# A two-layer attention and pooling encoder on one core: the rotation's swapped product in two buffers, the pooling weights split ahead of k's rotation, the query means by threes

## The chip, the core and the metric

The kernel is one program on one core of a Trainium2 chip. TensorE (PE) multiplies, VectorE (DVE) and ScalarE (ACT) and GpSimd (POOL) do the elementwise work, and SyncE's queue (SP) starts the loads. The metric is device microseconds for one launch, lower is better; a comparison uses medians over several runs.

## What is computed

512 tokens of width 1024 with 16 learned tokens ahead of them (528 rows) go through two layers. Each layer has an attention half and a gated MLP half. Cut to what matters here:

```python
xn = rms_norm(h, attn_norm_g[l])
q, k, v, u = jnp.split(xn @ w_in[l], splits, axis=-1)
q = apply_rope(rms_norm(q, q_norm_g[l]), cos, sin) * q_scale      # 8 heads of 64
k = apply_rope(rms_norm(k, k_norm_g[l]), cos, sin)                # 2 heads of 64
attn = sliding_sink_attention(q, k, v, sinks[l])                  # chunks of 64, window 2 chunks
pool = multiscale_pool(u, w_pool[l], pool_scale[l])               # trailing means of 2, 4, 8, 16
h = h + jnp.concatenate([attn, pool], axis=-1) @ w_out[l]
xn = rms_norm(h, ffn_norm_g[l])
h = h + (gelu(causal_dwconv(xn @ w_gate[l])) * (xn @ w_up[l])) @ w_down[l]
# apply_rope: concatenate([x1 * c - x2 * s, x2 * c + x1 * s])
```

## The kernel before, in words

Everything stands transposed: features on the 128 partitions, the 528 tokens along the row. Each float32 product is made of three passes in a reduced format: weights and activations are split into a high part (`w_hi`, `x_hi`, by ACT) and a low part (`w_lo`, `x_lo`, by DVE), and PE adds hi·hi, hi·lo and lo·hi. A load of 256 weight columns is a "unit"; units alternate between two buffers. `split_hi(unit)` is one ACT copy of 128x2048 (line 409), `split_lo(unit)` one DVE subtraction of the same size (line 420). Unit 3 (`U_U23`) holds the pooling branch's columns 2 and 3, unit 4 (`U_U01`) its columns 0 and 1.

Each engine runs a list that is written out by hand, in order; semaphores join the lists. There is no scheduler. Ahead of the softmax blocks of a layer PE computes k, v, q0 to q3 (each 8 rows of 6 matmuls of 264 tokens, line 567), then:

- `q_means(kv)` (line 676): nine matmuls with two moving columns each that give the mean squares of the query heads. The profile records each as two. They need the squares that ACT wrote (`q_squares`, lines 1204 and 1205) and go to the same PSUM slot that `scores(1)` takes later.
- `u3_rows(a, b)`: rows a to b of the tile u3, the last column group of the pooling branch, which needs both parts of unit 3.
- `fill(a, b)`: half rows (three matmuls) of the other pooling tiles, laid between the attention steps.
- `scores(b)`, `probs_T(b)`, `heads(b)`: the attention of block b, nine blocks.

The rotation has a pass per tile in the order q0, k, q1, q2, q3. For each: DVE multiplies by the sine into `sine` (which lies in `v_T`; `sine_part`, lines 1579 and 1582), ACT copies it with the 32-row quarters swapped into `rot_s` (`shift`, four copies, line 1221), POOL multiplies by the cosine into `rot_c` (lines 1073 and 1078) and adds the two into `q_rot` (lines 1082 and 1083). For k, DVE does the addition (line 1617) and writes `k_dup`. There is one `rot_s`, so `shift(n)` waits until tile n-1 has been added.

ACT also copies the keys into windows (`k_win`, lines 1282 and 1286), turns the means into roots (`q_rms`, line 1212), and does the exponentials (`exps`, line 1297). DVE takes the reciprocal of the roots (`q_scales`, line 1635), the row maxima (lines 1670 to 1675) and the division by the sums. POOL makes the running sums of the pooling branch (`group`, line 1096), which DVE turns into `pooled` (line 1589).

## Time and profile before

| | us |
|---|---|
| median of 3 runs | 1064.39 |
| the three runs | 1064.53, 1064.39, 1061.08 |
| the profiled execution, whole | 1060.28 |
| its span, first to last instruction | 1057.7 |
| TensorE's mean granted clock in it | 0.995 of full |

Of the span PE is busy 98%, DVE 65%, ACT 44% and POOL 10%. A row of the timeline gives an instruction's start in us from the span's beginning, its duration in us, engine, line, operation, what it writes and reads, shapes, and how many were merged; a bracket at the end says how long the engine had been idle and who released it. Layer 0's attention half lies at about 30 to 125 us, layer 1's at about 553 to 650 us.

### The profile page before, as it was taken

To read this page: it belongs to the slowest core of one execution; us is meant where nothing else is said; L and a number is where in the kernel's file an instruction comes from. 1 tells how busy PE (TensorE), PEld (TensorE's weight loads), DVE (VectorE), ACT (ScalarE), POOL (GpSimd) and SP (SyncE) were. 2 spreads that over 40 slices of the span, in tenths; PEclk is the share of its full clock that TensorE was granted. 3 is DMA by queue.
4 is the path that set the end of the run, shared out by engine and by line. 5 is a ranking of instruction groups with operands and counts; after the bars stand their busy time and mean duration, and the time that the engine had idled before them with its cause. 6 is when DMAs were issued, how large, how long until landed. Compare 5 with 4: busy or idle time off the path is not lost.

```text
span 1057.7 us, 18708 instructions
## 1 busy us (share of the span) xinstructions
PE 1037.7 (98%) x7880; PEld 991.9 (94%) x7880; DVE 686.5 (65%) x1018; ACT 464.1 (44%) x706; POOL 104.1 (10%) x108
## 2 busy tenths in 40 slices
PE   7999999999999999999999999999999999999998
PEld 7988999999999999999999989999989999899987
DVE  6678644569945599455546794556697566975452
ACT  6886534434423343223348773453343233432322
POOL 1253000110001100010003510000000000000000
PEclk9999999999999999999999899999999999999999
DMA  7211232222333222322231203223223332233212
GB/s 235 81 50 41 90 111 81 81 82 79 106 100 115 81 81 80 120 81 90 93 98 41 90 2 120 80 84 116 80 73 120 90 117 81 71 122 90 98 60 79
DMA packets 94106, 94.94 MB, mean 90 GB/s; under 512 B 3424, under 2 KB 92856, under 8 KB 94024
## 3 DMA queue, kind: packets, MB, share of 16 engines
q1 hardware_dynamic: 93456, 93.58, 27.7%
q8 instruction: 62, 1.02, 0.4%
q10 hardware_dynamic: 312, 0.18, 0.1%
q14 instruction: 20, 0.16, 0.0%
q0 software_dynamic: 256, 0.01, 0.0%
HBM read 91.65 MB, written 2.10 MB: 89 GB/s over the span
## 4 chain that ended last, share of the span: by engine, by line
PE 84%; DVE 8%; ACT 5%; issue 2%; DMA 1%; POOL 0%; SPq 0%; DVEq 0%; ACTq 0%; POOLq 0%
PE slot L567 65%; PE slot L951 12%; PE slot L769 2%; ACT rot_s L1221 2%; PE slot L801 1%; PE slot L616 1%; PE slot L1011 1%; PE slot L829 1%; PE slot L836 1%; DVE ms_work L1607 1%; DVE h L1912 1%; DMA x_in<-in_x 1%; PE slot L818 0%; DVE m_op_lo L1876 0%; ACT w_hi L409 0%
## 5 line engine op out<-in xcount | busy, mean ns | idle before, releaser
L567 PE MATMUL slot<-x_hi,w_hi 128*128 128x264 f32 (+2 forms) x1516 | 354.9, 301 | 3.4 <-DVE w_lo L420 3.0
L567 PE MATMUL slot<-x_lo,w_hi 128*128 128x264 f32 (+2 forms) x1516 | 351.5, 299 | 0.0
L567 PE MATMUL slot<-x_hi,w_lo 128*128 128x264 f32 (+2 forms) x1516 | 351.1, 298 | 0.0
L567 PEld LDWEIGHTS slot<-x_hi,w_hi 128*128 128x128 f32 x1516 | 247.3, 190 | 15.0 <-issue 3.9
L567 PEld LDWEIGHTS slot<-x_hi,w_lo 128*128 128x128 f32 x1516 | 245.9, 190 | 7.5
L567 PEld LDWEIGHTS slot<-x_lo,w_hi 128*128 128x128 f32 x1516 | 246.0, 190 | 7.3
L420 DVE TENSOR_TENSOR w_lo<-raw,w_hi 128x2048 fp32r<-128x2048 f32 (+2 forms) x68 | 154.3, 2270 | 91.6 <-ACT w_hi L409 91.6
L409 ACT ACTIVATE w_hi<-raw 128x2048 fp32r<-128x2048 f32 (+2 forms) x68 | 123.9, 1822 | 150.8 <-PE slot L567 95.8
L1115 POOL TENSOR_TENSOR work<-work 128x528 f32<-128x528 f32 (+1 forms) x32 | 41.9, 1308 | 707.1 <-DVE work L1836 348.6
L1394 ACT ACTIVATE work<-gate,par_all 128x528 f32<-128x528 f32 (+1 forms) x44 | 31.9, 731 | 134.8 <-DVE gate L1563 67.8
L951 PE MATMUL slot<-m_op_hi,w_hi 128*128 128x264 f32 (+1 forms) x256 | 73.7, 288 | 1.3 <-DVE h L1912 0.8
L951 PE MATMUL slot<-m_op_lo,w_hi 128*128 128x264 f32 (+1 forms) x256 | 72.7, 284 | 1.2 <-DVE m_op_lo L1876 1.2
L951 PE MATMUL slot<-m_op_hi,w_lo 128*128 128x264 f32 (+1 forms) x256 | 72.3, 283 | 0.0
L1912 DVE TENSOR_TENSOR h<-slot,h 128x264 f32<-128x264 f32 (+1 forms) x128 | 53.1, 425 | 20.5 <-PE slot L951 17.8
L1400 ACT ACTIVATE work<-work,par_all 128x528 f32<-128x528 f32 (+1 forms) x44 | 31.8, 730 | 78.4 <-DVE work L1827 78.4
L447 ACT ACTIVATE w_hi<-w_sum 128x1024 fp32r<-128x1024 f32 x32 | 33.8, 1057 | 53.3 <-DVE w_sum L1894 38.2
L951 PE MATMUL slot<-m_op_hi,w_ext_hi 128*128 128x264 f32 (+1 forms) x192 | 53.9, 282 | 0.0
L951 PE MATMUL slot<-m_op_hi,w_ext_lo 128*128 128x264 f32 (+1 forms) x192 | 53.8, 282 | 0.0
L951 PE MATMUL slot<-m_op_lo,w_ext_hi 128*128 128x264 f32 (+1 forms) x192 | 53.4, 282 | 0.0
L951 PEld LDWEIGHTS slot<-m_op_hi,w_hi 128*128 128x128 f32 x256 | 48.1, 188 | 3.4 <-issue 2.7
L951 PEld LDWEIGHTS slot<-m_op_lo,w_hi 128*128 128x128 f32 x256 | 48.1, 188 | 2.0 <-DVE m_op_lo L1876 2.0
L951 PEld LDWEIGHTS slot<-m_op_hi,w_lo 128*128 128x128 f32 x256 | 48.1, 188 | 0.0
(209 smaller groups left out, 1663.2 us busy)
## 6 DMA issues: line engine op xcount, KB each, us to landing
raw<-in_w_gate SPq DMA_DIRECT2D x44, 512.0 KB, 4.8
raw<-in_w_up SPq DMA_DIRECT2D x44, 512.0 KB, 4.4
raw<-in_w_down SPq DMA_DIRECT2D x32, 512.0 KB, 4.5
raw<-in_w_in SPq DMA_DIRECT2D x19, 512.0 KB, 4.9
raw<-in_w_out SPq DMA_DIRECT2D x16, 512.0 KB, 4.0
raw<-in_w_down SPq DMA_DIRECT2D x16, 384.0 KB, 3.8
x_in<-in_x SPq DMA_DIRECT2D x4, 512.0 KB, 6.9
out<-y_out SPq DMA_DIRECT2D x4, 256.0 KB, 2.3
```

Source lines behind the costliest of these rows:

```text
L409: ins = nc.scalar.activation(w_hi[s][:, a:b], raw[s][:, a:b], ACT.Copy)
L420: ins = nc.vector.tensor_tensor(w_lo[s][:, a:b], raw[s][:, a:b], w_hi[s][:, a:b].bitcast(f32), ALU.subtract)
L447: nc.scalar.activation(dst, src, ACT.Copy).then_inc(opnd_hi[n], 1)
L567: ins = nc.tensor.matmul(out_part, w[ws][:, r, cols], a[:, k, tokens], start=first and n == 0 and w is w_hi and a is a_hi, stop=end and w ...
L616: ins = nc.tensor.matmul(slot[s][:, half, 0:HALF], w[0][:, k, col:col + P], a[:, k, half * HALF:(half + 1) * HALF], start=k == 0 and n == ...
L769: ins = nc.tensor.matmul(slot[s][:, half, 0:n], w[unit % 2][:, k, t * P:(t + 1) * P], a[:, k, t0 + half * n:t0 + (half + 1) * n], start=k ...
L951: ins = nc.tensor.matmul(dst, part[s][w][:, wn, kk], m_op[a][:, m, kk, 0:width], start=first and kk == kks[0] and n == 0 and name in ("P1" ...
L1115: nc.gpsimd.tensor_tensor(up[c][:, t0:], up[c][:, t0:], conv[c][:, t0:], ALU.mult)\
L1221: ins = nc.scalar.activation(rot_s[to:to + 32], sine[fr:fr + 32], ACT.Copy)
L1394: nc.scalar.activation(conv[c][:, t0:], gate[c][:, 2 + t0:], ACT.Copy, scale=par[:, tap:tap + 1])\
L1400: nc.scalar.activation(conv[c][:, t0:], conv[c][:, t0:], ACT.Gelu, bias=par[:, bias:bias + 1])\
L1912: nc.vector.tensor_tensor(rows, bank, rows, ALU.add).then_inc(h_added, 1)
```

## The change

1. `rot_s` becomes a list of two buffers; the second is `sumsq`, which is idle at that time. Tile n uses buffer n % 2 (k and q2 the second), so `shift(n)` waits for tile n-2 to be added in place of tile n-1. `rot_c` and `sine` stay single.
2. Unit 3 is split earlier: ACT does `split_hi(3)` between `shift(0)` and `shift(1)`, DVE does `split_lo(3)` and then q1's sine product ahead of k's additions.
3. ACT's later order: `shift(3)` ahead of `q_squares(2)`; `q_rms(0)` and `shift(4)` ahead of `q_squares(3)` and `split_hi(4)`; the key windows move from behind `shift(2)` to behind `split_hi(4)`.
4. PE's `q_means(0)` is cut in three pieces of three blocks, each behind one row of u3; `q_means(1)` likewise between half rows of `fill`. No arithmetic is added or left out.

```diff
-            rot_s = sb(sc, "rot_s", [P, L])
+            rot_s = [sb(sc, "rot_s", [P, L]), sumsq]
...
-                q_means(0)
-                u3_rows(0, 6)
+                u3_rows(0, 1)
+                q_means(0, 0, 3)
+                u3_rows(1, 2)
+                q_means(0, 3, 6)
+                u3_rows(2, 3)
+                q_means(0, 6, 9)
+                u3_rows(3, 7)
                 fill(0, 2)
-                u3_rows(6, 7)
-                fill(2, 3)
                 u3_rows(7, 8)
-                fill(3, 6)
-                q_means(1)
+                fill(2, 4)
+                q_means(1, 0, 3)
+                fill(4, 5)
+                q_means(1, 3, 6)
+                fill(5, 6)
+                q_means(1, 6, 9)
                 scores(0)
...
                     act.wait_ge(sine_ready, l * 5 + (n + 1))
-                    if n > 0:
-                        act.wait_ge(*rotated_before(l, n))
+                    if n > 1:
+                        act.wait_ge(*rotated_before(l, n - 1))
...
                 q_squares(0)
                 shift(0)
+                split_hi(act, l, 3)
                 shift(1)
                 q_squares(1)
-                split_hi(act, l, 3)
                 shift(2)
...
+                shift(3)
                 q_squares(2)
-                shift(3)
+                q_rms(0)
+                shift(4)
                 q_squares(3)
                 split_hi(act, l, U_U01)
-                q_rms(0)
-                shift(4)
+                key_windows()
                 q_rms(1)
...
                 q_tile(1)
+                split_lo(dve, l, 3)
+                sine_part(2)
                 dve.wait_ge(rotc_ready, l + 1)
                 dve.wait_ge(rots_ready, l * 5 + 2)
```

ACT's list in layer 0 ahead of the first exponentials, as it was (`w_hi` 128x2048 is a unit's high part, `rot_s` the swapped product, `q_scale` the roots):

```order
L1221 ACTIVATE rot_s<-v_T 32x528 x4
L1282 ACTIVATE k_win<-k_dup 128x7x16
L1286 ACTIVATE k_win<-k_dup 128x7x128
...
L1205 ACTIVATE head_sq<-head 128x8x64
L1221 ACTIVATE rot_s<-v_T 32x528 x4
...
L409 ACTIVATE w_hi<-raw 128x2048
L1212 ACTIVATE q_scale<-slot,eps 128x18
L1221 ACTIVATE rot_s<-v_T 32x528 x4
L1212 ACTIVATE q_scale<-slot,eps 128x18
L1297 ACT_TABLE_LOAD
```

The same stretch now, `sumsq` being the second buffer:

```order
L1231 ACTIVATE rot_s<-v_T 32x528 x4
L1231 ACTIVATE sumsq<-v_T 32x528 x4
...
L1215 ACTIVATE head_sq<-head 128x8x64
L1222 ACTIVATE q_scale<-slot,eps 128x18
L1231 ACTIVATE rot_s<-v_T 32x528 x4
...
L409 ACTIVATE w_hi<-raw 128x2048
L1293 ACTIVATE k_win<-k_dup 128x7x16
L1297 ACTIVATE k_win<-k_dup 128x7x128
...
L1222 ACTIVATE q_scale<-slot,eps 128x18
L1309 ACT_TABLE_LOAD
```

The key windows stood behind the third swap and stand now behind unit 4's high part; both remaining swaps stand ahead of that part.

DVE's list around k's additions in layer 0, as it was (`w_lo` is a unit's low part, `v_T` the sine product):

```order
L1563 TENSOR_TENSOR head<-slot,rinv 128x528
L1617 TENSOR_TENSOR k_dup<-rot_c,rot_s 64x528 x4
L1582 TENSOR_TENSOR v_T<-head,sq 128x528
L420 TENSOR_TENSOR w_lo<-raw,w_hi 128x2048
L1563 TENSOR_TENSOR head<-slot,rinv 128x528
```

and now:

```order
L1576 TENSOR_TENSOR head<-slot,rinv 128x528
L420 TENSOR_TENSOR w_lo<-raw,w_hi 128x2048
L1595 TENSOR_TENSOR v_T<-head,sq 128x528
L1632 TENSOR_TENSOR k_dup<-rot_c,sumsq 64x528
L1632 TENSOR_TENSOR k_dup<-rot_c,sumsq 64x528 x3
L1576 TENSOR_TENSOR head<-slot,rinv 128x528
```

Unit 3's low part and q1's sine product moved ahead of the four additions.

## Rows read from the trace of the kernel before

**Rows 1.** The page, part 1: busy time, share of the span, instructions

```profile
PE 1037.7 (98%) x7880; PEld 991.9 (94%) x7880; DVE 686.5 (65%) x1018; ACT 464.1 (44%) x706; POOL 104.1 (10%) x108
```

**Rows 2.** Who waited for whom, PE: us in total, times, longest us

```profile
PE slot L567 <- DVE w_lo L420: 3.0, 3, 1.2
...
PE slot L829 <- DVE probs_meta L1698: 0.9, 3, 0.4
```

**Rows 3.** The timeline of PE, layer 0: start us, duration us

```profile
54.51 2.06 PE L676 MATMUL slot<-cst,head_sq 128*128 128x2 f32 x18
57.77 0.48 PE L567 MATMUL slot<-x_hi,w_hi 128*128 128x264 f32 x2 [1.19 <-DVE w_lo L420]
...
69.71 0.62 PE L801 MATMUL slot<-k_dup,q_rot 64*128 64x16 f32 x8 [0.26 <-POOL q_rot L1083]
...
81.71 0.68 PE L829 MATMUL slot<-probs_meta,v_meta 128*128 128x128 f32 x4
```

**Rows 4.** Busy us (instructions) of PE, PEld, DVE, ACT, POOL by stretch, then PEclk

```profile
54.50:70.00 15.50, 14.05 (x110) 13.94 (x108) 10.32 (x9) 13.62 (x24) 10.00 (x10) 0.89 0.10 26
592.00:602.00 10.00, 9.76 (x75) 8.86 (x75) 7.95 (x23) 6.65 (x26) 5.13 (x6) 0.83 0.32 107
70.00:80.00 10.00, 9.59 (x85) 8.66 (x85) 9.26 (x28) 7.89 (x32) 4.27 (x5) 1.00 0.28 95
100.00:110.00 10.00, 8.62 (x71) 7.24 (x70) 9.17 (x26) 8.42 (x23) 1.28 (x2) 1.00 0.00 1
```

**Rows 5.** The timeline of PE, layer 1

```profile
580.65 0.48 PE L567 MATMUL slot<-x_hi,w_hi 128*128 128x264 f32 x2 [1.20 <-DVE w_lo L420]
...
605.62 0.68 PE L829 MATMUL slot<-probs_meta,v_meta 128*128 128x128 f32 x4 [0.44 <-DVE probs_meta L1698]
```

**Rows 6.** The timeline of ACT, layer 0

```profile
48.00 2.61 ACT L1221 ACTIVATE rot_s<-v_T 32x528 f32<-32x528 f32 x4 [3.12 <-DVE v_T L1579]
...
51.32 1.90 ACT L409 ACTIVATE w_hi<-raw 128x2048 fp32r<-128x2048 f32 x1
...
56.96 0.30 ACT L1282 ACTIVATE k_win<-k_dup 128x112 f32<-128x112 f32 x1
...
59.03 0.24 ACT L1204 ACTIVATE head_sq<-head 128x64 f32<-128x64 f32 x1
...
63.14 1.90 ACT L409 ACTIVATE w_hi<-raw 128x2048 fp32r<-128x2048 f32 x1
```

**Rows 7.** The timeline of DVE, layer 0

```profile
40.28 2.28 DVE L420 TENSOR_TENSOR w_lo<-raw,w_hi 128x2048 fp32r<-128x2048 f32 x1
...
50.71 2.86 DVE L1617 TENSOR_TENSOR k_dup<-rot_c,rot_s 64x528 f32<-64x528 f32 x4 [2.13 <-ACT rot_s L1221]
...
54.22 3.40 DVE L420 TENSOR_TENSOR w_lo<-raw,w_hi 128x2048 fp32r<-128x2048 f32 x1
...
58.34 1.27 DVE L1582 TENSOR_TENSOR v_T<-head,sq 128x528 f32<-128x528 f32 x1
...
65.14 3.02 DVE L420 TENSOR_TENSOR w_lo<-raw,w_hi 128x2048 fp32r<-128x2048 f32 x1 [1.76 <-ACT w_hi L409]
68.08 0.69 DVE L1563 TENSOR_TENSOR u_sb<-slot,rinv 128x528 f32<-128x528 f32 x1
69.86 0.38 DVE L1635 RECIPROCAL q_scale<-q_scale 128x36 f32<-128x36 f32 x1 [1.09 <-ACT q_scale L1212]
...
70.69 1.05 DVE L1672 TENSOR_TENSOR nmax<-nmax,q_scale 128x4 f32<-128x4 f32 x1
...
75.15 0.70 DVE L1589 SCALAR_TENSOR_TENSOR pooled<-run_a,u_sb 128x528 f32<-128x528 f32 x1
```

**Rows 8.** The timeline of POOL, layer 0

```profile
57.77 1.29 POOL L1083 TENSOR_TENSOR q_rot<-rot_c,rot_s 128x512 f32<-128x512 f32 x1
...
64.68 1.33 POOL L1078 TENSOR_TENSOR rot_c<-head,sq 128x528 f32<-128x528 f32 x1
...
69.53 1.06 POOL L1096 TENSOR_TENSOR run_b<-u_sb 128x528 f32<-128x528 f32 x1
```

More of the change, by code:

```diff
@@ L669, in project, with q_means @@
                     dense(s, unit % 2, c * P, eight, x_hi, x_lo, ready=ready).then_inc(filled[s], 1)
-                def q_means(kv):
-                    s = open_slot(f"qn{kv}", l)
-                    pe.wait_ge(headsq_ready, l * 5 + (2 * kv + 3))
-                    for b in range(NB):
+                def q_means(kv, b0, b1):
+                    s = ps.slot(f"qn{kv}")
+                    if b0 == 0:
+                        open_slot(f"qn{kv}", l)
+                        pe.wait_ge(headsq_ready, l * 5 + (2 * kv + 3))
+                    for b in range(b0, b1):
                         ins = nc.tensor.matmul(slot[s][:, 0, 2 * b:2 * b + 2], head_sq[:, b, :],
                                                cst[:, C_BLK:C_BLK + P:HEAD_DIM], start=True, stop=True)
-                    ins.then_inc(filled[s], 1)
+                    if b1 == NB:
+                        ins.then_inc(filled[s], 1)
                 if l > 0:
@@ L1080, in rotated @@
                     kv, cols = j // 2, slice(j % 2 * CHUNK, (j % 2 + 1) * CHUNK)
-                    chunks = [r[:, N_META:].rearrange("p (b q) -> p b q", q=CHUNK) for r in (rot_c, rot_s)]
-                    nc.gpsimd.tensor_tensor(q_rot[:, kv, 0, cols], rot_c[:, 0:CHUNK], rot_s[:, 0:CHUNK], ALU.add)
+                    chunks = [r[:, N_META:].rearrange("p (b q) -> p b q", q=CHUNK) for r in (rot_c, rot_s[n % 2])]
+                    nc.gpsimd.tensor_tensor(q_rot[:, kv, 0, cols], rot_c[:, 0:CHUNK], rot_s[n % 2][:, 0:CHUNK], ALU.add)
                     nc.gpsimd.tensor_tensor(q_rot[:, kv, 1:, cols], *chunks, ALU.add).then_inc(q_ready, 1)
@@ L1217, in shift @@
                     act.wait_ge(sine_ready, l * 5 + (n + 1))
-                    if n > 0:
-                        act.wait_ge(*rotated_before(l, n))
+                    if n > 1:
+                        act.wait_ge(*rotated_before(l, n - 1))
                     for to, fr in ((0, 32), (32, 0), (64, 96), (96, 64)):
-                        ins = nc.scalar.activation(rot_s[to:to + 32], sine[fr:fr + 32], ACT.Copy)
+                        ins = nc.scalar.activation(rot_s[n % 2][to:to + 32], sine[fr:fr + 32], ACT.Copy)
                     ins.then_inc(rots_ready, 1)
@@ L1274, in _, with key_windows @@
                 shift(0)
+                split_hi(act, l, 3)
                 shift(1)
                 q_squares(1)
-                split_hi(act, l, 3)
                 shift(2)
-                act.wait_ge(k_ready, l + 1)
-                for kv in range(N_KV_HEADS):
-                    nc.scalar.activation(k_win[:, kv, :, 0:N_META],
-                                         k_dup[:, kv, 0:N_META].unsqueeze(1).broadcast_to([P, NWIN, N_META]), ACT.Copy)
-                    keys = k_dup[:, kv, N_META:]
-                    windows = bass.AP(keys.tensor, keys.offset, [list(keys.ap[0]), [CHUNK, NWIN], [1, 2 * CHUNK]])
-                    ins = nc.scalar.activation(k_win[:, kv, :, N_META:], windows, ACT.Copy)
-                ins.then_inc(kwin_ready, 1)
+                def key_windows():
+                    act.wait_ge(k_ready, l + 1)
+                    for kv in range(N_KV_HEADS):
+                        nc.scalar.activation(k_win[:, kv, :, 0:N_META],
+                                             k_dup[:, kv, 0:N_META].unsqueeze(1).broadcast_to([P, NWIN, N_META]), ACT.Copy)
+                        keys = k_dup[:, kv, N_META:]
+                        windows = bass.AP(keys.tensor, keys.offset, [list(keys.ap[0]), [CHUNK, NWIN], [1, 2 * CHUNK]])
+                        ins = nc.scalar.activation(k_win[:, kv, :, N_META:], windows, ACT.Copy)
+                    ins.then_inc(kwin_ready, 1)
                 def exps(b):
@@ L1617, in _ @@
                         ins = nc.vector.tensor_tensor(k_dup[half * HEAD_DIM:(half + 1) * HEAD_DIM, kv],
-                                                      rot_c[src], rot_s[src], ALU.add)
+                                                      rot_c[src], rot_s[1][src], ALU.add)
                 ins.then_inc(k_ready, 1)
-                sine_part(2)
-                split_lo(dve, l, 3)
                 for j in (2, 3):
```

## The prediction

> **What bounds the kernel now.** The page's first part comes first: PE is busy 98% of the span [rows 1], so time can be won only where PE waits or runs slow. The table of waits shows little to win: 3.0 us in three waits for a unit's low part, 0.9 us for DVE's copy of the probabilities [rows 2]. PE's timeline puts two of the three at one place, once per layer: after the nine small matmuls of `q_means(0)` (2.06 us) PE waits 1.19 us in layer 0 [rows 3] and 1.20 us in layer 1 [rows 5] for unit 3. In the table by stretches the granted clock is 0.89 of full from 54.5 to 70 us: part of the stretch ran at 1.2 in place of 2.4 GHz. That costs (1 - 0.89) x 15.5 = 1.7 us. Layer 1 has the same fall behind its wait, and a further one at 592 to 602 us, (1 - 0.83) x 10 = 1.7 us [rows 4]. What PE had done before the clock fell is: the two-column matmuls and the wait. Behind `scores(0)` the reader should look at DVE: 9.26 of 10 us busy from 70 to 80 us and 9.17 from 100 to 110, where PE has only 8.62 [rows 4]. There PE and DVE take turns in releasing each other, and whoever starts late keeps the whole attention half late.
>
> So there are two questions: how much earlier does PE reach `scores(0)`, and how much earlier does DVE start its softmax work. The later of the two is what the kernel gains. I work both in layer 0's times.
>
> **PE's side.** The low part of unit 3: ACT sat idle 3.12 us ahead of 48.00 [rows 6], and the high part (1.90) now goes there, done by 46.8. DVE, free at 48.6 in its 2.13 us of idleness [rows 7], subtracts for 2.28 us (the row at 40.28, undisturbed [rows 7]); k's cosine product on POOL holds it up for some 0.6 us, so 51.4. PE asks at 54.51 [rows 3]: 3.1 us to spare, wait gone, 1.2 us. The clock: each piece of three means is a third of 2.06, 0.69 us, and a row of u3 stands between them. A row costs 0.72: from 54.51 to 69.71 there are 15.20 us [rows 3], less 2 x 2.06, two waits (1.19 and 0.26) and 1.7 of clock, over 11 rows' worth of work. No stretch of near idleness as long as before (2.06 + 1.19) is left, so I take the first fall as gone: 1.7 us. The wait of 0.26 for POOL's last rotation [rows 3] goes too, see below. Against this stand four more changes between small and large matmuls. No row prices one; PE was granted 10 us and busy 9.59 in the stretch with some eight such changes [rows 4], so at most 0.05 each by that and nothing below, 0.15 at most if each also exposes a weight load; I take 0.12, 0.5 us. Sum: 1.2 + 1.7 + 0.3 - 0.5 = **2.7 us earlier** at `scores(0)`, 67.0.
>
> A rule of the Trainium skill speaks against the splitting. TensorE: Matmul & The Clock Gate, Part 1, says that the slow state is the default, that activity lifts it and idleness brings it back; by it small matmuls would be activity, the 1.19 us wait alone would have cost the clock, and spacing the means would be worth nothing. The trace bears this out poorly: the second fall in layer 1 follows the small matmuls of `q_means(1)` with no long wait near it. By the rule the sum would lose nothing but the price of the four changes, since the wait goes in any case.
>
> **DVE's side.** Here the moved work is late instead of early. k's four additions stood at 50.71 [rows 7]. They now follow the subtraction (51.4) and q1's sine product (0.65): 52.0 to 54.9, 1.3 us later. POOL may take q1 only then (`rot_c` is single): cosine product 1.33 [rows 8], done 56.2. DVE's sine product of q2 waits for it; such a pair excludes each other, as the row at 58.34 shows: 1.27 us in place of 0.65, up to the end of POOL's 57.77 + 1.29 [rows 7, 8]. So sine 56.9, POOL's additions (0.32 + 1.29) 58.5. ACT's swap of q2 is a 2.61 us piece [rows 6]: 59.5. It no longer waits for q1's addition, which is what the second buffer buys. Then the squares of q2 and the first roots, 1.0 us, to 60.5; q3's sine is there at 60.5; swap of q3 to 63.1; squares of q3 0.7: unit 4's high part starts at **63.8**, against 63.14 before [rows 6]. It ends at 65.7. POOL's last additions end at 65.0 in place of 69.5 (its row of 1.06 at 69.53 is the next piece of work [rows 8]), so `scores(0)` no longer waits for them, and POOL is out of DVE's way: the subtraction of unit 4 needs 2.28 in place of 3.02 and ends at 68.0, against 68.1 before. The scaling of u3 (0.69) ends at 68.6, as before. The two delays and the gain cancel.
>
> What comes earlier is the last step. Before, the reciprocal of the roots at 69.86 had waited 1.09 us for ACT, which waited for PE's `q_means(1)` [rows 7]. Now the means are there by 67.0; ACT does the key windows first (56.96 to 59.03, 2.1 us [rows 6]), 65.7 to 67.8, and the root by 68.0. The windows are thus hidden under DVE's subtraction; without that cover they would be on the path. The reciprocal starts at 68.65, **1.2 us earlier**. POOL's running sums start at 68.7 in place of 69.53 and collide with DVE's small operations as before (1.05 us for one of 0.16 [rows 7]); the pooled tile moves from 75.15 [rows 7] to about 74.0. DVE then has no hole of its own up to 81.3, so PE's `heads(0)` at 81.71 [rows 3] moves by 1.15 and not by 2.7: the other 1.5 us are given back as waits of PE at `probs_T(0)`, `scores(3)` and the first pooling map. **Layer 0: -1.15 us.**
>
> **Layer 1.** From the end of the wait for unit 3 to `heads(0)` it is 81.71 - 57.77 = 23.94 us in layer 0 and 605.62 - 580.65 = 24.97 in layer 1 [rows 3, 5]. The 1.03 more is what layer 1's second fall of the clock cost after slack. If the clock falls again there, PE has 1.5 us of lead to absorb its 1.7; if it does not, the same. So layer 1 comes out like layer 0's new time: -1.15 - 1.03 = **-2.2 us**. Behind `heads(0)` nothing changes, up to the places where DVE lets PE go.
>
> **Sum.** -1.15 - 2.2 = -3.35 on the profiled 1060.28: 1056.9. The profiled execution is 4.1 us below the median, near the lowest of the three. I know of no reason for that gap to change, so the forecast on the median's scale is 1064.39 - 3.35 = **1061.0 us**. Bounds of the unknown parts: if one small DVE operation misses its gap between two of POOL's, 0.4 less per layer; if DVE has slack that I don't see, up to PE's 2.7 per layer.
>
> **The rivals.**
> - *PE keeps its whole lead* (DVE's start doesn't matter). 2.7 + 2.7 + 1.03 = 6.4, and 0.5 for a spared fall: 1057.5. For it: PE is busy 98% and its waits are small [rows 1, 2]. Against: DVE is over 90% busy exactly there [rows 4], and the 0.44 us wait at 605.62 [rows 5] shows it already binding.
> - *DVE starts no earlier.* The root or unit 4's high part comes 1.2 us later than I put it (one swap waiting for a POOL turn). Layer 0 gains nothing, layer 1 the 1.03: about 1063.3.
> - *The clock falls all the same* during the half-dense stretch, which is longer than before, and again at `scores(0)`. Then PE has 2.7 - 1.7 - 1.7 = -0.7 in layer 0 less what the old waits hid, and -0.9 us in layer 1: near -0.6 in all, 1063.8. The second fall in layer 1 speaks for it. The same page of the Trainium skill says that the activity monitor runs free of the kernel's start, so a fall may come in one run and not the next; no row of one execution shows that.
> - *Slower.* POOL and DVE exclude each other on `rot_c`'s and `sine`'s products; my chain lets DVE go first when both wait, at 56.2 and 59.9 us. If POOL takes both turns, each puts one addition pair (1.6 us) ahead of the sine, and everything behind it: unit 4's high part 67.0, the windows end 71.0, the reciprocal at 71.3 in place of 69.86. The point of decision is a start of that high part after 65.0; at 67.0 it is +1.45 in layer 0, +0.4 in layer 1: 1066.2. For it: k's rotation is certainly 1.3 us later. Against: the sine product asks first in both cases. SBUF — State Buffer in the Trainium skill, Who interferes with whom, says that issue order decides who blocks, which favours DVE; no row here has both waiting at once.
> - *The early split isn't early*, because unit 3's data has not come: its load would have to land later than 44.9 us; it is not in any wait, and the wait before was for DVE, not for a load [rows 2]. Then the 1.2 us stay on PE, which has 1.5 us of lead over DVE: no change to the sum. I give it no chance of its own.
>
> **How the numbers follow.** Forecast 0.45; PE's whole lead 0.10; no earlier start 0.22; clock falls 0.13; slower 0.08; the rest is spread. The range takes in the first four with their bounds: 1057.0 to 1064.3. What this kernel's measurement can tell from no change is about 0.3%, 3.2 us. My forecast of 3.35 lies just across it, so its 0.45 is split 0.3 and 0.15; with PE's whole lead and part of the rest that is faster 0.44; within 0.3% 0.49; slower 0.07.
>
> **What the profile after would show.** Right: no wait of PE for a unit's low part behind q3; full clock from 54.5 to 66 us; `scores(0)` near 67 us; unit 4's high part near 63.8; the reciprocal near 68.7; new PE waits of some 1.5 us between 72 and 82 us for DVE's or ACT's probabilities; `heads(0)` near 80.5 in layer 0. Wrong: if `heads(0)` moves by as much as `scores(0)`, DVE wasn't the bound; if the reciprocal stands at 69.9 or later, the rotation chain was longer than I worked out; if the clock is below 1 behind the interleaved means, the activity was still too thin.

## The result, and the profile after

| | before | after |
|---|---|---|
| median, us | 1061.12 (10 runs, 1058.91 to 1064.53) | 1055.83 (10 runs, 1055.25 to 1057.68) |
| profiled execution, whole | 1060.28 | 1057.14 |
| its span | 1057.7 | 1054.3 |
| mean granted clock in it | 0.995 | 0.997 |

The ratio is 0.9949, 95% interval 0.9934 to 0.9964: faster by 0.5%, some 5.4 us. The forecast was 1061.0 with a range of 1057.0 to 1064.3. The median measured lies 1.2 us below the range. Three executions among the experiments took two to four times as long as all others (one of `e_old_act_order`, its profiled one, one of `e_before_filled` and one of the kernel before beside them) and are left out of every figure. The ten runs of the kernel before contain the three that the prediction had; with seven more its median is 3.3 us lower, 1061.12 in place of 1064.39.

Yet between the two *profiled* executions the spans differ by 3.4 us, which is the 3.35 of the sum almost to the digit. So two questions stand: is that agreement real, term by term, and where do the other 2 us come from?

The page after, part 1, and the table of PE's waits, to be held against [rows 1, 2]:

```profile
PE 1037.6 (98%) x7880; PEld 991.5 (94%) x7880; DVE 683.7 (65%) x1018; ACT 464.3 (44%) x706; POOL 102.6 (10%) x108
```

```profile
PE slot L567 <- DVE pool_lo L1608: 1.3, 2, 0.6
...
PE slot L567 <- DVE w_lo L420: 0.6, 1, 0.6
...
PE slot L832 <- DVE probs_meta L1711: 0.5, 2, 0.2
```

PE's busy time is the same to 0.1 us. Of the three waits for a unit's low part one is left; in the place of the other two stand two of 0.6 us for `pool_lo`, the low part of the pooled tile, at the first pooling map.

PE's timeline after, layer 0 and then the same place of layer 1. In this execution the prologue, which the change does not touch, ran later: ACT and DVE waited at 16.4 us for the transposed input, and from there on everything up to the end of q3 stands 0.5 us later. So 0.5 has to be taken off layer 0's times before they are held against [rows 3]:

```profile
55.76 0.72 PE L678 MATMUL slot<-cst,head_sq 128*128 128x2 f32 x6
57.17 0.72 PE L678 MATMUL slot<-cst,head_sq 128*128 128x2 f32 x6
...
64.36 0.80 PE L678 MATMUL slot<-cst,head_sq 128*128 128x2 f32 x6
...
67.17 0.62 PE L804 MATMUL slot<-k_dup,q_rot 64*128 64x16 f32 x8
...
69.03 1.15 PE L804 MATMUL slot<-k_dup,q_rot 64*128 64x80 f32 x8
...
80.14 0.36 PE L567 MATMUL slot<-pool_hi,w_hi 128*128 128x264 f32 x1 [0.63 <-DVE pool_lo L1608]
...
80.68 0.57 PE L832 MATMUL slot<-probs_meta,v_meta 128*128 128x128 f32 x3
...
601.57 0.36 PE L567 MATMUL slot<-pool_hi,w_hi 128*128 128x264 f32 x1 [0.64 <-DVE pool_lo L1608]
602.11 0.68 PE L832 MATMUL slot<-probs_meta,v_meta 128*128 128x128 f32 x4
```

`scores(0)` starts at 67.17 - 0.5 = 66.7 (forecast 67.0) and waits for nothing. A shared start makes the comparison cleaner: the end of q3, which is where the first means stood before (54.51) and where the row of u3 ahead of them stands now (55.03). From there to `heads(0)` it was 27.20 us in layer 0 and 28.24 in layer 1; it is 25.65 and 25.66. I call this the **q3 interval**; it is 1.55 and 2.58 us shorter, where 1.15 and 2.2 had been forecast.

The stretches after, busy us of PE, PEld, DVE, ACT and POOL and then PE's clock, for [rows 4]:

```profile
54.50:70.00 15.50, 15.50 (x130) 15.16 (x128) 7.97 (x11) 12.75 (x21) 10.24 (x10) 0.94 0.07 16
70.00:80.00 10.00, 9.46 (x72) 8.37 (x70) 9.48 (x28) 7.81 (x35) 4.38 (x6) 0.92 0.38 128
577.00:592.00 15.00, 15.00 (x126) 14.65 (x126) 6.88 (x11) 12.33 (x21) 10.45 (x11) 0.95 0.06 18
592.00:602.00 10.00, 9.34 (x70) 8.33 (x69) 9.51 (x27) 8.20 (x37) 4.46 (x5) 0.91 0.38 131
```

The clock still falls, once per layer, now behind `scores(0)` (`scores(1)` at 69.03 takes 1.15 us, against 0.68 for the same matmuls at 71.19 in the kernel before, at full clock): 0.06 x 15.5 + 0.08 x 10 = 1.7 us' worth in layer 0. And yet the interval is shorter than before. PE is busy 15.50 of 15.50 us ahead of it, and DVE 9.48 of 10 behind it.

ACT, DVE and POOL after, layer 0, for [rows 6 to 8]:

```profile
45.42 1.92 ACT L409 ACTIVATE w_hi<-raw 128x2048 fp32r<-128x2048 f32 x1
...
57.20 2.60 ACT L1231 ACTIVATE sumsq<-v_T 32x528 f32<-32x528 f32 x4 [2.12 <-DVE v_T L1595]
60.52 0.26 ACT L1222 ACTIVATE q_scale<-slot,eps 128x18 f32<-128x18 f32 x1
60.80 2.61 ACT L1231 ACTIVATE rot_s<-v_T 32x528 f32<-32x528 f32 x4
64.12 1.89 ACT L409 ACTIVATE w_hi<-raw 128x2048 fp32r<-128x2048 f32 x1
...
67.97 0.26 ACT L1222 ACTIVATE q_scale<-slot,eps 128x18 f32<-128x18 f32 x1
```

```profile
49.03 2.80 DVE L420 TENSOR_TENSOR w_lo<-raw,w_hi 128x2048 fp32r<-128x2048 f32 x1
...
52.37 2.85 DVE L1632 TENSOR_TENSOR k_dup<-rot_c,sumsq 64x528 f32<-64x528 f32 x4
...
56.06 1.11 DVE L1595 TENSOR_TENSOR v_T<-head,sq 128x528 f32<-128x528 f32 x1
...
66.11 2.29 DVE L420 TENSOR_TENSOR w_lo<-raw,w_hi 128x2048 fp32r<-128x2048 f32 x1 [5.35 <-ACT w_hi L409]
68.32 0.70 DVE L1576 TENSOR_TENSOR u_sb<-slot,rinv 128x528 f32<-128x528 f32 x1
68.94 0.37 DVE L1648 RECIPROCAL q_scale<-q_scale 128x36 f32<-128x36 f32 x1
...
74.33 0.70 DVE L1602 SCALAR_TENSOR_TENSOR pooled<-run_a,u_sb 128x528 f32<-128x528 f32 x1
```

```profile
63.83 1.28 POOL L1093 TENSOR_TENSOR q_rot<-rot_c,rot_s 128x512 f32<-128x512 f32 x1
...
69.10 1.07 POOL L1106 TENSOR_TENSOR run_b<-u_sb 128x528 f32<-128x528 f32 x1 [3.99 <-DVE u_sb L1576]
```

With 0.5 taken off, the chain stands where the working put it: k's additions at 51.9 (forecast 52.0), unit 4's high part at 63.6 (63.8), its low part done at 67.9 (68.0), the reciprocal at 68.4 (68.65, and 69.86 before), `pooled` at 73.8 (74.0). The subtraction of unit 4 takes 2.29 us with POOL out of the way, in place of 3.02, as forecast from the row at 40.28. q2's sine product took 1.11 beside POOL's cosine product (forecast 1.27).

### The profile page after: what moved, and what is told of

The parts are those of the page before. It is cut to its first block, busy times and chain, and to the rows that moved or that the text cites. A ratio compares the mean times of both kernels' runs of the same rounds, so it can differ in the third digit from the quotient of the medians.

```text
span 1054.3 us, 18706 instructions
## 1 busy us (share of the span) xinstructions
PE 1037.6 (98%) x7880; PEld 991.5 (94%) x7880; DVE 683.7 (65%) x1018; ACT 464.3 (44%) x706; POOL 102.6 (10%) x108
## 4 chain that ended last, share of the span: by engine, by line
PE 83%; DVE 9%; ACT 4%; issue 2%; DMA 1%; SPq 0%; DVEq 0%; ACTq 0%
PE slot L567 64%; PE slot L961 11%; PE slot L772 2%; PE slot L616 1%; DVE w_lo L420 1%; PE slot L1021 1%; ACT sumsq L1231 1%; DMA x_in<-in_x 1%; DVE h L1925 1%; PE slot L832 1%; PE slot L839 1%; DVE ms_work L1620 1%; PE slot L804 1%; DVE k_dup L1632 1%; DVE nmax L1683 1%
## 5 line engine op out<-in xcount | busy, mean ns | idle before, releaser
L420 DVE TENSOR_TENSOR w_lo<-raw,w_hi 128x2048 fp32r<-128x2048 f32 (+2 forms) x68 | 151.7, 2230 | 98.8 <-ACT w_hi L409 98.8
L961 PE MATMUL slot<-m_op_hi,w_hi 128*128 128x264 f32 (+1 forms) x256 | 73.8, 288 | 1.2 <-DVE h L1925 0.8
L961 PE MATMUL slot<-m_op_hi,w_lo 128*128 128x264 f32 (+1 forms) x256 | 72.3, 282 | 0.0
```

Of the source, the lines that this page charges most:

```text
L420: ins = nc.vector.tensor_tensor(w_lo[s][:, a:b], raw[s][:, a:b], w_hi[s][:, a:b].bitcast(f32), ALU.subtract)
L961: ins = nc.tensor.matmul(dst, part[s][w][:, wn, kk], m_op[a][:, m, kk, 0:width], start=first and kk == kks[0] and n == 0 and name in ("P1" ...
```

## The experiments

Two theories were put against each other at first. **Theory D**: DVE's start of the softmax work sets the attention half, and PE's lead is given back. **Theory P**: PE's arrival and its clock set it. Both speak of the kernel after first of all. A third, **theory F**, came out of the first runs: the falls of the clock are what costs the kernel before its 1 to 2 us more than the profiled pair shows. Every row of the tables was measured in five rounds, beside the kernel before on the same chip; the ratio is to that. The last column is the q3 interval in layer 0 and layer 1 of the profiled execution.

### Parts alone, and the same kernel again

| | median (range), us | ratio [95%] | q3 interval |
|---|---|---|---|
| c_before, the kernel before unchanged | 1060.22 (1059.65 to 1062.33) | 1.0001 [0.9988, 1.0014] | 28.19, 27.40 |
| e_no_spacing | 1056.70 (1055.43 to 1058.67) | 0.9966 [0.9954, 0.9978] | 25.63, 25.60 |
| e_split_only | 1063.73 (1062.79 to 1065.68) | 1.0038 [1.0026, 1.0050] | 29.35, 29.64 |
| e_buffers_only | 1061.84 (1059.32 to 1064.70) | 1.0012 [0.9999, 1.0025] | 28.23, 27.48 |

> The kernel before once more, for the span and the granted clock of each of its runs. If the falls of the clock that come in some runs and not in others make its spread of 5.6 us (1058.9 to 1064.5), its longer runs show the lower clock: one fall more (1.7 us lost) is about 0.0016 of mean clock less, so from 0.998 to 0.992 the span would grow by some 4 to 6 us. If the spread comes from the loads at the start, the clock and the span are unrelated. Ratio to the kernel before: 1.000.

c_before shows what an unchanged kernel does: the q3 interval is 28.19 and 27.40 us where the profile before had 27.20 and 28.24. The second fall of the clock stood in layer 1 there and stands in layer 0 here (granted clock 0.83 from 70 to 80 us). So a fall behind `scores(0)` costs the kernel before some 0.8 to 1.0 us (28.24 - 27.40 and 28.19 - 27.20), as the prediction said of layer 1, but **it isn't bound to a layer**. A fall ahead of `scores(0)` costs far less. In c_before's layer 1 the first fall was deeper than in the profile before (0.77 against 0.89 from 577 to 592 us) and `scores(0)` came 0.7 us later behind q3 (15.89 us in place of 15.21), without a wait; `heads(0)` still came 27.40 us behind q3, 0.20 more than the 27.20 of layer 0 before.

Its eleven spans reach from 1057.1 to 1060.4 us. The expectation had asked more of them: a clock between 0.998 and 0.992 that orders the spans. The clocks were 0.992 to 0.995, and of the four longest spans (1059.2 to 1060.4) three had 0.994, as had two of the shortest five (1057.7). Over all 88 runs of the kernel before whose spans are on record the two go together only in part: 30 runs with 0.995 have spans of 1057.0 to 1058.4, 17 with 0.992 have 1058.8 to 1061.1, but 37 with 0.994 reach from 1057.5 to 1061.4, and three with 0.993 lie at 1056.9 to 1057.6. Where a fall comes matters beside how much clock it takes.

e_no_spacing is the kernel after with the means whole and at their old places:

```diff
-                u3_rows(0, 1)
-                q_means(0, 0, 3)
...
+                q_means(0, 0, 9)
+                u3_rows(0, 6)
...
+                q_means(1, 0, 9)
                 scores(0)
```

> The changed kernel with the query means whole again, at their old places: early split and two buffers stay. Theory D (the start of DVE's softmax work sets the attention half, PE has 1.5 us of lead over it): the wait for unit 3 stays gone, the clock falls once in each layer, PE loses 1.7 - 0.5 = 1.2 us per layer, most of it out of its lead: 0 to 1 us slower than the changed kernel in all, 1056 to 1057. Theory P (PE's own time sets it): 2.4 us slower, 1058.2, and more if the clock falls a second time.

The q3 intervals are those of the kernel after. The cutting of the means is not what shortens them. Nor is it what keeps the clock up ahead of `scores(0)`, though the expectation had a fall behind the whole means. PE's timeline in layer 0:

```profile
54.85 2.06 PE L678 MATMUL slot<-cst,head_sq 128*128 128x2 f32 x18
56.77 0.49 PE L567 MATMUL slot<-x_hi,w_hi 128*128 128x264 f32 x2
...
66.89 0.62 PE L804 MATMUL slot<-k_dup,q_rot 64*128 64x16 f32 x8
```

The granted clock from 54.85 to 66.89 us is 1.00, and in layer 1 from 576.39 to 588.44 too. The same 2.06 us of small matmuls with the wait of 1.19 us behind them had 0.89 before. So the wait, and not the means alone, went with the first fall; the early split of unit 3 removes it, and the spacing adds nothing there. `scores(0)` starts 12.04 us behind the end of q3, with the spacing 12.14.

Its runs scatter more, though: the spans are 1053.2 to 1055.8 with the median at 1054.6, against 1053.1 to 1053.9 in thirteen of the fifteen runs of the kernel after (ten of the result, five of c_after). At the median that would be 1 us for the spacing, but the runs are of different chips and the intervals of the ratios overlap, so it isn't shown.

e_split_only takes the early split of unit 3 alone into the kernel before:

```diff
                 shift(0)
+                split_hi(act, l, 3)
                 shift(1)
                 q_squares(1)
-                split_hi(act, l, 3)
...
                 q_tile(1)
+                split_lo(dve, l, 3)
+                sine_part(2)
```

> The kernel before with nothing but unit 3's split and q1's sine product ahead of k's additions. Theory D: the wait of 1.2 us is gone on PE, but k's additions come 1.3 us later and the single rotation buffer passes that on to every later tile, so that scores(0) waits for POOL in its place and DVE starts later: 0 to 1.5 us slower than the kernel before, 1061 to 1062.6. Theory P: 2.4 us faster, 1058.7.

It is slower, though the wait that it was to take away is gone. PE's timeline of this kernel in layer 0 shows what came in its place:

```profile
65.29 2.17 PE L676 MATMUL slot<-cst,head_sq 128*128 128x2 f32 x18 [0.99 <-ACT q_scale L1212]
...
69.71 1.04 PE L801 MATMUL slot<-k_dup,q_rot 64*128 64x16 f32 x8 [2.25 <-POOL q_rot L1083]
```

`scores(0)` stands at 69.71 as before, but now behind 2.25 us of waiting for the last rotated tile, and it runs at half speed (1.04 us in place of 0.62). k's additions were put off, so the rotation ended no earlier.

e_buffers_only gives the kernel before the two buffers and nothing else:

```diff
-            rot_s = sb(sc, "rot_s", [P, L])
+            rot_s = [sb(sc, "rot_s", [P, L]), sumsq]
...
-                    if n > 0:
-                        act.wait_ge(*rotated_before(l, n))
+                    if n > 1:
+                        act.wait_ge(*rotated_before(l, n - 1))
```

> The kernel before with nothing but the second buffer for the swapped product. In the profile before no swap waited for the addition of the tile ahead of it as its last wait (each waited for its sine product or for ACT's own queue), so 0 us by both theories, 1061.1; if the buffer alone frees the chain, up to 1 us faster.

Nothing: ACT's old order puts other work ahead of the swaps, so a free buffer isn't used.

### How much lead does PE have?

| | median (range), us | ratio [95%] | q3 interval |
|---|---|---|---|
| e_pe_late8 | 1055.45 (1055.17 to 1055.96) | 0.9958 [0.9946, 0.9969] | 25.65, 25.66 |
| e_pe_late16 | 1055.12 (1054.99 to 1058.81) | 0.9965 [0.9951, 0.9978] | 25.66, 28.46 |
| e_dve_less | 1055.25 (1054.38 to 1057.77) | 0.9961 [0.9949, 0.9973] | 25.36, 25.33 |
| e_u3_first | 1053.99 (1053.47 to 1054.38) | 0.9942 [0.9929, 0.9955] | 24.19, 25.12 |

e_pe_late8 puts eight needless matmuls of 264 columns, 0.97 us, on PE between q3 and `scores(0)` of the kernel after in each layer, and e_pe_late16 sixteen, 1.94 us:

```diff
                 u3_rows(3, 7)
+                open_slot("u2a", l)
+                pe.wait_ge(evac[3], ps.before("heads0", l))
+                for n in range(8):
+                    nc.tensor.matmul(area[4], w_hi[1][:, 0, 0:P], x_hi[:, 0, 0:HALF], start=True, stop=True)
                 fill(0, 2)
```

> The changed kernel with 8 matmuls of 264 columns more on PE ahead of the second query means in each layer (they write a PSUM area that is overwritten right behind), 0.97 us per layer. Theory D (DVE's start sets the attention half and PE waits for it): at most 0.7 us slower in all. Theory P (PE's time sets it): 1.9 us slower.

> The same with 16 matmuls, 1.94 us per layer. Theory D: PE's lead of 0.6 (with a fall of the clock) to 1.5 us is used up, the rest shows: 1 to 2.7 us slower. Theory P: 3.9 us slower.

Eight cost nothing: `scores(0)` starts 13.03 us behind the end of q3 in layer 0, 0.9 later than in the kernel after, and `heads(0)` stands where it stood. In the profiled execution the clock is full (1.00) in both stretches of layer 0, and the interval is 25.65: the same as in the kernel after, whose clock fell there by 1.7 us' worth. **In the kernel after neither a fall nor a microsecond of extra work on PE moves `heads(0)`.** That refutes theory P; that it is DVE's start which binds is tested by e_u3_first below. Sixteen cost nothing either where the clock holds (layer 0, 25.66, clock 1.00 to 80 us), so PE's lead is at least 1.9 us; but they leave none for a fall: four runs have spans of 1053.2 and 1053.3 us (clock 0.998 to 1.0), two have 1056.4 and 1057.0 (0.997). The stretch of the profiled one, layer 1, clock 0.73 and DVE down to 7.70 us busy:

```profile
592.00:602.00 10.00, 10.00 (x68) 9.02 (x67) 7.70 (x22) 5.89 (x27) 3.27 (x4) 0.73 0.24 82
```

e_dve_less takes work from DVE in the middle of the softmax, e_u3_first lets it start earlier, by turning two lines of its list:

```diff
+                scaled("u3", u_sb[:, 0, PAD:])
                 split_lo(dve, l, U_U01)
-                scaled("u3", u_sb[:, 0, PAD:])
```

> The changed kernel where DVE computes the low part of the pooling map's weights for one element only (0.68 us of DVE before heads(0) in each layer becomes some 0.1). Theory D: the attention half ends 0.4 to 0.6 us earlier per layer, 0.8 to 1.2 us in all. Theory P: no change.

> The changed kernel with DVE's scaling of u3 ahead of unit 4's low part, in the 5.35 us in which DVE waits for ACT. It takes 0.7 us off DVE ahead of the reciprocal and lets POOL's running sums start 4 to 5 us earlier, out of the way of the row maxima. Theory D: 0.7 to 1.5 us per layer until PE binds, so 1.2 to 3 us faster than the changed kernel, 1052.8 to 1054.6. Theory P: no change, 1055.8.

Taking 0.7 us of DVE's work out gives back 0.3 per layer, less than expected: not all of that row was on the path. Its five spans reach from 1052.6 to 1055.8 us, so at the median (1055.25) nothing of it is seen. In e_u3_first the scaling fills part of the hole in which DVE waits for unit 4's high part. DVE's timeline:

```profile
63.13 0.71 DVE L1576 TENSOR_TENSOR u_sb<-slot,rinv 128x528 f32<-128x528 f32 x1 [3.15 <-PE slot L567]
65.26 2.29 DVE L420 TENSOR_TENSOR w_lo<-raw,w_hi 128x2048 fp32r<-128x2048 f32 x1 [1.42 <-ACT w_hi L409]
67.54 0.38 DVE L1648 RECIPROCAL q_scale<-q_scale 128x36 f32<-128x36 f32 x1
```

The reciprocal follows the subtraction at once, 13.28 us behind the end of q3 in place of 13.91. POOL's running sums start earlier too, and DVE's `pooled` stands 17.63 us behind the end of q3 in place of 19.30. The interval is 1.46 us shorter in layer 0, more than the 0.63 of the reciprocal, so the start of the softmax work is only one part. The pooled tile, moved out of its way, may be the other; no run parts them. In layer 1 the clock fell and 0.54 us are won. The five spans, 1051.4 to 1052.2, lie below every one of the kernel after, and the median is inside what theory D expected.

### The other orders

| | median (range), us | ratio [95%] |
|---|---|---|
| c_after, the kernel after unchanged | 1055.88 (1055.09 to 1056.45) | 0.9945 [0.9933, 0.9957] |
| e_spacing_only | 1073.52 (1072.36 to 1074.36) | 1.0111 [1.0097, 1.0125] |
| e_hi_early | 1054.12 (1051.79 to 1057.45) | 0.9933 [0.9913, 0.9952] |
| e_hi_early_no_spacing | 1055.12 (1053.23 to 1057.79) | 0.9942 [0.9926, 0.9957] |

> The changed kernel once more beside the kernel before on one chip, to size the change on more runs: the kernel before had its median at 59.9 to 60.2 over 1000 us on two other chips, 1 us lower than in the first comparison. If that comparison was a draw of slower runs of before, the difference is now 4.0 to 4.6 us, ratio 0.9957 to 0.9962; if 5.3 us is the change's size, 0.9949.

c_after repeats the result, and its profiled execution has a fall in layer 0 and none in layer 1, side by side:

```profile
70.00:80.00 10.00, 9.31 (x70) 8.22 (x70) 9.08 (x27) 8.23 (x38) 4.38 (x6) 0.92 0.38 127
...
592.00:602.00 10.00, 8.06 (x64) 6.80 (x62) 8.79 (x27) 8.02 (x36) 4.46 (x5) 1.00 0.41 128
```

The q3 interval is 25.67 us with the fall and 25.62 without. What the fall does is to fill PE's idleness (9.31 us busy in place of 8.06).

e_spacing_only is the kernel before with the PE order of the kernel after, and nothing else (edit: the first hunk of the change's diff, on PE's list).

> The kernel before with nothing but the query means by threes, so that a row of u3 stands ahead of them. Unit 3's low part still comes at about 57.7 us, so PE waits 3.1 us with the means queued behind the waiting row, and everything behind is 2.1 us later per layer less what the clock and DVE's slack give: 2 to 4.5 us slower than the kernel before, by either theory.

Twelve us slower (1073.52 against 1061.41 beside it), where 2 to 4.5 had been expected. The row is ACT's, in layer 0:

```profile
63.43 0.26 ACT L1214 ACTIVATE head_sq<-head 128x64 f32<-128x64 f32 x1 [4.91 <-PE slot L678]
```

PE stood for 3.06 us at a row of u3 whose weights weren't split yet, the means were queued behind that row, and ACT waited 4.91 us for the means with all swaps queued behind it. The spacing is harmless only because unit 3 is there early.

e_hi_early moves unit 4's high part behind the third swap in the kernel after; e_hi_early_no_spacing has the means whole as well:

```diff
                 shift(2)
+                split_hi(act, l, U_U01)
...
                 q_squares(3)
-                split_hi(act, l, U_U01)
                 key_windows()
```

> The changed kernel with unit 4's high part behind the third swap on ACT, in a hole of 2.1 us, in place of 64.1 us. Unit 4's low part and the scaling of u3 then fall into DVE's hole of 5.35 us, the reciprocal is bound by the second query means on PE (67.1 us) and moves from 68.9 to 67.5 us, and POOL's running sums end before the row maxima. Theory D (DVE's start sets the attention half): 1.5 to 2.5 us faster per layer, until PE binds: 3 to 5 us faster than the changed kernel, 1051 to 1053. Theory P: no change.

> The same with the query means whole at their old places. If the spacing was worth nothing in the changed kernel only because PE had a lead over DVE, it is worth something here, where that lead is gone: 1 to 3 us slower than with the spacing, since the clock falls behind the whole means. If the spacing is worth nothing anywhere: no difference.

With it the reciprocal no longer waits for DVE's subtraction, which now runs at 60.75, but for PE's second means. The q3 intervals are 25.19 us in layer 0, where the clock fell (0.89 from 70 to 80 us), and 24.14 in layer 1, where it did not (1.00). It holds the fastest run of all, 1051.79, and its scatter is wide: spans of 1049.7 to 1052.2 us at a clock of 0.998, and 1055.1 and 1055.7 at 0.994 and 0.992. DVE has caught up with PE, so PE's falls cost again, 1.05 us between the two layers. The median, 1.8 us below c_after, misses the 3 to 5 us that were expected. Without the spacing the median is 1.0 us higher, at the lower end of what was expected, but the two ratios' intervals overlap by far: what the spacing is worth here isn't shown either.

### What the kernel before is bound by

| | median (range), us | ratio [95%] | q3 interval |
|---|---|---|---|
| e_old_act_order | 1063.22 (1062.28 to 1065.50) | 1.0023 [1.0011, 1.0035] | none usable |
| e_act_order_only | 1064.31 (1063.44 to 1065.04) | 1.0033 [1.0021, 1.0045] | 30.13, 29.83 |
| e_act_order_buffers | 1061.67 (1061.07 to 1062.99) | 1.0013 [1.0005, 1.0022] | 28.59, 29.42 |
| e_before_filled | 1062.83 (1061.60 to 1064.93) | 1.0019 [1.0011, 1.0028] | 29.09, 29.46 |

e_old_act_order is the kernel after with ACT's list back in its old order but for the early split; the next two are the kernel before with ACT's new order from `shift(3)` on, without and with the two buffers:

```diff
+                shift(3)
                 q_squares(2)
-                shift(3)
+                q_rms(0)
+                shift(4)
                 q_squares(3)
                 split_hi(act, l, U_U01)
-                q_rms(0)
-                shift(4)
+                key_windows()
```

> The changed kernel with ACT's old order behind the third swap (key windows first, last swap behind unit 4's high part); early split, buffers and spacing stay. If ACT's order is what pays, the last swap ends at 67.8 us, POOL's last addition at 69.5 and scores(0) at 69.6 us as before: within 1 us of the kernel before per layer, 1059 to 1061. If the early split or the spacing pays, it stays with the changed kernel, 1056.

> The kernel before with nothing but ACT's new order. With one buffer the swap of q2 waits for POOL's addition of q1 and that of q3 for that of q2, while DVE's subtraction for unit 3 still stands in the chain: unit 4's high part ends near 68.8 us, the reciprocal at 71.8: 1.5 to 2 us slower per layer, 1063 to 1064. If the order pays by itself: 1057 or less.

> The same with the two buffers. The swaps don't wait for POOL's additions, but the sine of q2 still comes behind DVE's late subtraction for unit 3: unit 4's high part ends near 68.5 us, the reciprocal near 71.5: 1 to 1.6 us slower per layer than before, 1062 to 1063.5. If the buffers and the order pay without the early split: 1057 or less.

None of them gains; e_old_act_order, which has everything but ACT's later order, is even 2 us above what was expected of it. With the new order but one buffer, unit 4's high part waits behind both swaps and starts at 67.5 us, the reciprocal at 72.3. With the buffers added it is 66.1 and 71.0. Only with the early split as well, which takes 1.9 us of ACT's time from between the swaps, does it come to 63.6 and 68.4. The parts of this change are worth nothing or less than nothing one by one; together they are worth 5 us. One pair was not run: the early split and ACT's new order with a single buffer. So what the second buffer adds to those two isn't shown.

e_before_filled puts ten needless matmuls into the 1.2 us in which PE of the kernel before waits for unit 3:

```diff
                 q_means(0)
+                for n in range(10):
+                    nc.tensor.matmul(slot[0][:, 1, 0:HALF], x_hi[:, 0, 0:P], x_hi[:, 0, 0:HALF], start=True, stop=True)
                 u3_rows(0, 6)
```

> The kernel before with 10 matmuls of 264 columns in PE's wait for unit 3 (1.2 us of work in a wait of 1.2 us; they write a PSUM bank that nobody reads). They keep TensorE's clock up where it fell in every run: mean clock 0.995 becomes 0.998. Theory F (before, PE had no lead over DVE and the rotation, so that each further fall of the clock costs about 1 us, and that made its median 1 to 3 us longer than its best run): PE gains a lead of 1.7 us, the best run stays near 1058.9, the spread narrows to 2 us and the median comes down by 1 to 2 us. If the falls have nothing to do with the spread, the median stays and the spread with it; if the first fall had cost its 1.7 us per layer, the best run comes down by 3 us.

Neither what theory F says nor a gain of 3 us came: the best of its runs is 1061.60 us. The failure tells most about the kernel before. The filling did what it was to do there. The stretches (PE's clock third from the end of a row), PE's timeline and DVE's, layer 0:

```profile
60.00:66.00 6.00, 6.00 (x52) 6.00 (x52) 2.23 (x3) 5.90 (x10) 3.73 (x4) 1.00 0.00 0
70.00:80.00 10.00, 10.00 (x71) 8.98 (x69) 7.34 (x23) 5.53 (x26) 3.80 (x5) 0.76 0.20 67
```

```profile
56.02 1.46 PE L845 MATMUL slot<-x_hi 128*128 128x264 f32 x10
...
69.26 1.04 PE L801 MATMUL slot<-k_dup,q_rot 64*128 64x16 f32 x8 [1.77 <-POOL q_rot L1085]
```

```profile
68.25 0.36 DVE L1637 RECIPROCAL q_scale<-q_scale 128x36 f32<-128x36 f32 x1
70.40 0.22 DVE L1672 TENSOR_REDUCE nmax<-slot 128x4 f32<-128x64 f32 x1 [1.79 <-PE slot L801]
```

The first fall is gone (clock 1.00 from 60 to 66 us) and no wait for unit 3 is left. From the first means to `scores(0)` it is 69.26 - 54.09 = 15.17 us; before it was 15.20 [rows 3]. **Not a tenth is won.** PE comes 1.5 us earlier to POOL's last rotated tile and waits 1.77 us for it in place of 0.26. DVE's reciprocal is earlier too, and DVE then waits 1.79 us for `scores(0)`. Behind PE's longer wait the clock falls, at the costliest place, and the kernel is 2 us slower. In layer 1 it is the same: 15.14 us in place of 15.21, with a wait of 1.77 us for POOL.

## Why the prediction was right or wrong

**The level: wrong, the largest part of the miss.** The step that failed reads: "The profiled execution is 4.1 us below the median, near the lowest of the three. I know of no reason for that gap to change." There was one. The gap was not a constant of the measurement but the place of one execution, and of a median of three, within a scatter of 5.6 us. With ten runs the median is 1061.12, 3.3 us lower, and the gap 0.8; after it is -1.3, the profiled execution lying *above* the median. Applied to the ten-run median, the unchanged sum gives 1061.12 - 3.35 = 1057.8. That is 2.0 us too high, and inside the range once the range is moved down by the same 3.3.

**The scatter itself: not seen.** I treated the falls of the clock as features of one execution ("layer 1's second fall"). c_before shows the second fall moving between layers, at 0.8 to 1.0 us each time, in a kernel whose PE is 0.26 us ahead of the next bound at `scores(0)`. The kernel after has a lead of 1.9 us or more, and a fall costs nothing (c_after: 25.67 with one, 25.62 without). The span of the eleven c_before runs has its median at 1057.9 and its lowest at 1057.1; that of the fifteen runs of the kernel after at 1053.5 and 1053.1. So 4.0 us are the gain of the best against the best. Between the medians it is 4.4 us by c_before and 6.1 by the eleven runs of the kernel before beside c_after (1059.6), so 0.4 to 2 us more come from scatter that the new kernel mostly doesn't pay (one of its fifteen runs does: clock 0.992, span 1055.9). That the falls are the cause of that rest is supported from the other side: taking the lead away (e_pe_late16, e_hi_early) brings a scatter of 4 to 6 us back, and the long runs are those with the lower clock. In the kernel before itself it isn't shown: clock and span go together only in part, and theory F's own test, e_before_filled, only moved a fall.

**PE's side: right in its sum, with two terms misjudged.** `scores(0)` came 3.0 us earlier (66.7 measured, 67.0 forecast). The sum was "1.2 + 1.7 + 0.3 - 0.5": the wait, the clock, POOL and the new pieces. The first two are real, but they are worth nothing by themselves. e_before_filled fills the wait and keeps the clock, PE arrives 1.5 us earlier, and `scores(0)` wins 0.03 us; e_split_only removes the wait and wins nothing. POOL's last addition, ended by the rotation's chain, stood right behind PE, and the 0.26 us in [rows 3] were all that showed of it. The prediction did move that chain (forecast 65.0, measured 65.1 - 0.5 = 64.6 us), and only so could PE's terms count; as a term of 0.3 it was undervalued. The 1.7 of the clock came with the wait and not with the spacing, as e_no_spacing shows. The term of 0.5 for four more changes was sized too high: with the spacing `scores(0)` is 12.14 us behind q3, without it 12.04, so all four cost 0.1 us. The other three terms fit: 15.20 less 1.19, 0.26 and 1.7 is 12.05.

**DVE's side: right.** The landmarks stand within 0.3 us, and the direction of the binding (PE's lead is given back) is shown by e_pe_late8. The give-back showed elsewhere than I said: not as waits at `probs_T(0)` and `scores(3)`, but as matmuls at half speed that nobody waited for, and as 0.63 us at the first pooling map, which I had named as the third place. Where no fall came, in c_after's layer 1, PE stood idle for 1.9 of the 10 us behind `scores(0)`, near the 1.5 of the forecast.

**The sizes of the two terms: too small.** "Layer 0: -1.15 us" measured -1.55 (-1.4 at the later `probs_T`), "-2.2" measured -2.58. The reciprocal is 1.4 us earlier and not 1.2, since unit 4's high part came 0.2 earlier; what makes up the rest is open. In the sum -3.9, less the 0.5 us of a later start, is the -3.4 of the profiled spans. So the near agreement with 3.35 is half chance.

**The rivals.** "PE keeps its whole lead" (1057.5) is nearest in number and refuted as a mechanism by e_pe_late8. "DVE starts no earlier" did not happen: the reciprocal stands at 68.4. "The clock falls all the same" happened by half, not ahead of `scores(0)` but right behind it and in both layers, and cost nothing: its price assumed that PE binds. "The early split isn't early" did not happen: unit 3's high part ran at 45.42 - 0.5 us and PE waited for no low part behind q3. The slower case did not happen: DVE's sine product of q2 and POOL's cosine product overlapped (56.06 and 55.30) and DVE went on.

**The clock and the skill.** The fall did not come behind the first spaced means; it came behind `scores(0)`, when PE had been busy without a break since before 54.5 us. The Trainium skill, TensorE: Matmul & The Clock Gate, Part 1, lets idleness bring the slow state back. Of the first fall the runs agree with it, against the prediction's reading: with the wait gone and the means whole, e_no_spacing was granted 1.00 up to `scores(0)`. Of the second they don't: by that rule there would be no fall behind `scores(0)`, and this trace has 0.94 and 0.92 granted in the two stretches, with no wait of PE ahead of it. e_before_filled is the other half: a wait of 1.77 us between small matmuls, and 0.76 behind it.

## What to carry to other kernels

A short wait at the end of a long one (0.26 us here) can be the true bound: ask of each chain that joins at a point when it alone would let it go, and test it by filling the longer wait with idle work. Where a moved piece waits for another moved piece, the parts of a change can each be worth nothing, so a part that shows no gain alone is not thereby useless. Take a level from ten runs, and count what a lead of one engine is worth in runs, not in one profile: here a lead of 1.9 us paid for a fall of the clock (25.67 with one, 25.62 without).

The best versions found are e_u3_first, 1.5 us below e_pe_late8 on the same chip with a scatter of 0.9 us, and e_hi_early, 1.8 us below c_after at the median but with a scatter of 5.7 us. Their ratios, 0.9942 and 0.9933, have intervals that overlap with that of the kernel after. Only e_u3_first is told apart from it by its spans; those of e_hi_early lie on both sides. The two were not tried together.

## What the runs showed of the hardware

- The same program has its falls of TensorE's clock at other places from run to run (before: second fall in layer 1; c_before: in layer 0), and in 88 runs of the kernel before mean clocks of 0.990 to 0.995 go with spans from 1056.9 to 1062.6 us.
- Nine whole means (2.06 us of two-column matmuls) with no wait behind them left the granted clock at 1.00 up to `scores(0)` in both layers (e_no_spacing); with a wait of 1.19 us behind them it was 0.89 (before).
- A fall ahead of `scores(0)` cost the kernel before little (0.20 us of the interval at a clock of 0.77 in c_before's layer 1), one behind it 0.8 to 1.0 us.
- A fall came behind small matmuls without any wait of PE (0.94 and 0.92 in the two stretches of layer 0 after), and in e_pe_late8 and c_after some of these places had none (1.00).
- DVE's subtraction of 128x2048 took 2.29 us with POOL idle, 2.80 where it began beside a POOL product, and 3.02 before, where POOL's product lay over its beginning and the additions over its end.
